# A fused transformer program: the second layer's memory keys and values, the residual's normalised tiles, and unread products, in other places

**Profiler page.** How to read it: one execution, slowest core, us unless ns; L and a number is a source line. 1 busy time by engine, 2 the same in 40 slices (tenths; PEclk the granted TensorE clock), 3 DMA queues, 4 the chain that set the end, 5 groups by cost and what they waited for, 6 DMA issues and landing times.

```text
span 2662.3 us, 39208 instructions
## 1 busy us (share of the span) xinstructions
PE 2424.7 (91%) x16572; PEld 2153.5 (81%) x16572; DVE 1462.2 (55%) x2489; ACT 1149.9 (43%) x2158; POOL 78.4 (3%) x56
## 2 busy tenths in 40 slices
PE   8987999899899897989997997899999899777999
PEld 8976888788899896979996755687787689767999
DVE  7776554455565554546647995533333522535665
ACT  5552222446455554545544353432232423434554
POOL 0012222000000000000000000000000000000000
PEclk9998999999999997999998997999999999988999
DMA  6423445444254451434441200222222222403444
GB/s 245 148 82 118 176 175 181 168 159 143 95 188 153 159 184 50 160 126 146 171 169 70 96 0 32 76 83 87 95 81 100 97 95 96 158 0 115 161 171 140
DMA packets 49311, 329.38 MB, mean 124 GB/s; under 512 B 5360, under 2 KB 6512, under 8 KB 15344
## 3 DMA queue, kind: packets, MB, share of 16 engines
q1 hardware_dynamic: 46944, 320.19, 33.9%
q10 hardware_dynamic: 2192, 6.69, 0.7%
HBM read 325.80 MB, written 1.05 MB: 123 GB/s over the span
## 4 chain that ended last, share of the span: by engine, by line
PE 81%; DVE 12%; ACT 5%; issue 1%; DMA 0%; SPq 0%; ACTq 0%; DVEq 0%
PE psum L366 63%; DVE conv L2302 3%; PE psum L1497 2%; PE psum L924 2%; PE psum L1152 2%; PE psum L1141 2%; PE psum L1149 2%; DVE piece_lo L354 1%; PE psum L2392 1%; ACT piece_hi L332 1%; DVE rstd L1585 1%; DVE norm_tiles L1595 1%; PE psum L1488 1%; PE psum L1696 1%; PE psum L930 1%
## 5 line engine op out<-in xcount | busy, mean ns | idle before, releaser
L354 DVE TENSOR_TENSOR piece_lo<-ring,piece_hi 128x512 fp32r<-128x512 f32 (+1 forms) x1100 | 712.9, 652 | 815.6 <-ACT piece_hi L332 804.1
L332 ACT ACTIVATE piece_hi<-ring 128x512 fp32r<-128x512 f32 (+1 forms) x1100 | 654.2, 599 | 919.5 <-PE psum L366 909.9
L366 PE MATMUL psum<-modulated_hi,piece_hi 128*128 128x512 f32 (+1 forms) x1152 | 399.5, 347 | 40.3 <-DVE modulated_lo L1621 26.5
L366 PE MATMUL psum<-x_hi,piece_hi 128*128 128x256 f32 x1392 | 401.2, 288 | 27.6 <-DVE piece_lo L354 14.2
L366 PE MATMUL psum<-x_lo,piece_hi 128*128 128x256 f32 x1392 | 397.0, 285 | 0.0
L366 PE MATMUL psum<-modulated_lo,piece_hi 128*128 128x512 f32 (+1 forms) x1152 | 396.9, 345 | 0.0
L366 PE MATMUL psum<-x_hi,piece_lo 128*128 128x256 f32 x1392 | 396.9, 285 | 0.0
L366 PE MATMUL psum<-modulated_hi,piece_lo 128*128 128x512 f32 (+1 forms) x1152 | 396.6, 344 | 0.0
L366 PEld LDWEIGHTS psum<-x_hi,piece_hi 128*128 128x128 f32 x1392 | 269.5, 194 | 32.8 <-DVE piece_lo L354 16.5
L366 PEld LDWEIGHTS psum<-modulated_hi,piece_hi 128*128 128x128 f32 x1152 | 220.4, 191 | 74.3 <-issue 40.7
L366 PEld LDWEIGHTS psum<-x_lo,piece_hi 128*128 128x128 f32 x1392 | 269.6, 194 | 0.7 <-issue 0.5
(11 more groups left out here) (393 smaller groups left out, 3779.3 us busy)
## 6 DMA issues: line engine op xcount, KB each, us to landing
ring<-in_w_ada SPq DMA_DIRECT2D x48, 1024.0 KB, 4.8
ring<-in_w SPq DMA_DIRECT2D x44, 1024.0 KB, 4.8
ring<-in_gu SPq DMA_DIRECT2D x44, 1024.0 KB, 4.8
ring<-in_w_ret SPq DMA_DIRECT2D x24, 1024.0 KB, 4.8
ring<-in_w_in SPq DMA_DIRECT2D x23, 1024.0 KB, 4.8
ring<-in_w SPq DMA_DIRECT2D x32, 704.0 KB, 4.0
ring<-in_down SPq DMA_DIRECT2D x32, 704.0 KB, 4.0
ring<-in_w_kv SPq DMA_DIRECT2D x16, 1024.0 KB, 4.8
```

What stands on the lines that cost most here:

```text
L332: act.activation(k.piece_hi[p % PIECES][:, 0:hi - lo], k.ring[s % RING][:, lo:hi], ACT.Copy).then_inc(*m.up("piece_hi"))
L354: dve.tensor_tensor(k.piece_lo[p % PIECES][:, 0:hi - lo], k.ring[s % RING][:, lo:hi], k.piece_hi[p % PIECES][:, 0:hi - lo].bitcast(F32), A ...
L366: ins = pe.matmul(out, l, r, start=start and q == 0, stop=stop and q == 2)
```

**Starting point.**

| | before |
|---|---|
| device time, median of 3 (lowest to highest) | 2661.6 us (2660.42 to 2666.8) |
| the profiled execution's own time | 2663.8 us |
| its span in the trace | 2662.3 us |
| PE busy | 2424.7 us (91%) |
| DVE busy | 1462.2 us (55%) |
| ACT busy | 1149.9 us (43%) |
| mean granted TensorE clock | 0.96 |
| PE in the chain that ended last | 81% |

**Computes.**

```python
def _layer_norm(x, g, b):
...
def _memory_cross_attention(x, mem, wq, wkv, wo):
    bsz, s, _ = x.shape
    m = mem.shape[1]
    q = (x @ wq).reshape(bsz, s, XATTN_HEADS, XATTN_HEAD_DIM)
    k, v = jnp.split(mem @ wkv, 2, axis=-1)
...
    sc = jnp.einsum("bshd,bmhd->bhsm", q, k).astype(F32) * XATTN_HEAD_DIM ** -0.5
    p = jax.nn.softmax(sc, axis=-1).astype(v.dtype)
    o = jnp.einsum("bhsm,bmhd->bshd", p, v).reshape(bsz, s, D_MODEL)
    return o @ wo

def _swiglu(x, w13, w2):
    gate, up = jnp.split(x @ w13, 2, axis=-1)
    return (jax.nn.silu(gate) * up) @ w2
```

**Change tried.** The norm class gets a list of slabs to run beside it (`between`). Layer 1's keys and values no longer stand whole beside `ln_m1`: three slabs go beside `ln_x0`, two beside `ln_f0`, three stay beside `ln_m1`. `ln_m0` keeps its eight with another interleaving. The residual's eight tiles are no longer written ahead of the next linear's pieces but between them, in all the norms of the first block that feed a linear; the feed-forward network's early Silu instruction on a constant goes. `pe_warm` issues full-float32 products of 512 columns whose results nobody reads: 10, 2 and 4 in the RWKV mixer, 5 and 13 in retention, and after every norm without slabs beside it, 2 (6 where the norm has 512 columns).

```diff
@@ -122,7 +123,7 @@
-M_MK, M_MV = ([Matrix(f"w_kv{l}", 4, row0=r) for l in range(2)] for r in (0, 4))
+M_KV = [[Matrix("w_kv0", n, row0=r) for r, n in ((0, 4), (4, 4))], [Matrix("w_kv1", n, row0=r) for r, n in ((0, 3), (3, 1), (4, 1), (5, 3))]]
@@ -261,7 +262,7 @@
-        self.behind_of = behind_of
+        self.behind_of = [f"{behind_of}.out{r}" for r in range(4)] if isinstance(behind_of, str) else behind_of
@@ -407,7 +408,8 @@
-def pe_slab(k, L, j):
+def pe_slab(k, L, j, ops=iter(())):
     pe, m = k.pe, k.m
     by = 2 if j == 0 and L.by_tiles else 1
     for part in range(0, PARTS, by):
@@ -421,9 +423,16 @@
             elif L.behind_of:
-                pe.wait_ge(*m.at(f"{L.behind_of}.out{r}"))
+                pe.wait_ge(*m.at(L.behind_of[r]))
         ins = pe_tiles(k, L, part // 2) if by == 2 else pe_piece(k, L, j, part)
         ins.then_inc(*m.up("piece_used", by=by))
+        next(ops, None)
+def pe_warm(k, n, bank=7):
+    for _ in range(n):
+        k.pe.matmul(k.bank(bank), k.cc("ident"), k.con[:, 0:512], start=True, stop=True)
@@ -435,10 +444,12 @@
-def act_linear(k, L, take=None):
+def act_linear(k, L, take=None, ops=iter(())):
     for j in range(L.m.slabs):
-        act_round(k, ahead(k, L.first + j))
+        for part in range(PARTS):
+            act_piece(k, PARTS * ahead(k, L.first + j) + part)
+            next(ops, None)
@@ -1047,6 +1058,8 @@
         ins.then_inc(*m.up("rwkv_pe", "rwkv.kk_norm"))
+        pe.wait_ge(*m.at("rwkv.bv7"))
+        pe_warm(k, 10, 6)
@@ -1324,6 +1337,7 @@
             self.heads_of(self.CS, h, f"rwkv.ym{h}")
+        pe_warm(k, 2, 3)
         pe_slab(k, self.A, 0)
@@ -1335,6 +1349,8 @@
         pe_slab(k, self.A, 3)
+        pe.wait_ge(*m.at("mixa.out0"))
+        pe_warm(k, 4, 0)
@@ -1516,7 +1533,53 @@
+    def pe_between(self):
+        for g in range(self.done_behind, len(self.groups)):
+            self.pe_mean(g)
+        yield
+        yield
+        yield
+        for u in range(4):
+            self.pe_var(u)
+            if u % 2:
+                yield
+    def act_between(self):
+        yield
+        for us in ((0, 1), (2,), (3,)):
+            for u in us:
+                self.act_square(u)
+            yield
+        yield
+        self.act_root()
+        for t in range(DT):
+            self.act_high(t)
+            yield
+    def dve_between(self):
+        for us in ((0, 1), (2,), (3,)):
+            for u in us:
+                self.dve_centre(u)
+            yield
+        yield
+        yield
+        self.dve_reciprocal()
+        for t in range(DT):
+            self.dve_scale(t)
+            if t:
+                self.low(t - 1)
+            yield
+        self.low(DT - 1)
     def pe(self):
+        if self.between:
+            ops = self.pe_between()
+            for L, j, _ in self.between:
+                pe_slab(self.k, L, j, ops)
+            in_turn(ops)
+            return
         if self.centre:
@@ -1525,6 +1588,7 @@
                 self.pe_var(u)
+        pe_warm(self.k, 2 if self.n == T else 6)
@@ -1560,6 +1624,18 @@
         act.activation(k.eps[:, 3:4], k.eps[:, 2:3], ACT.Sqrt)
+        if self.between:
+            act_piece(k, PARTS * self.between[0][0].first + PARTS - 1)
+            first, self.outs = self.act_between(), self.act_outs()
+            ops = in_row(first, self.outs)
+            for L, j, take in self.between:
+                for part in range(PARTS):
+                    act_piece(k, PARTS * ahead(k, L.first + j) + part)
+                    next(ops, None)
+                act.wait_ge(m.sem("piece_used"), L.last_piece(j))
+                take(j)
+            in_turn(first)
+            return
@@ -1569,9 +1645,19 @@
         if self.dst and not self.silu:
-            for t in range(DT):
-                self.act_out(t)
-        m.name(f"{nm}.act", "norm_act")
+            self.outs = self.act_outs()
+            if not self.split:
+                in_turn(self.outs)
+        else:
+            m.name(f"{nm}.act", "norm_act")
+    def act_outs(self):
+        for t in range(DT):
+            self.act_out(t)
+            if t == DT - 1:
+                self.k.m.name(f"{self.name}.act", "norm_act")
+            yield
@@ -1597,6 +1683,16 @@
         k, m, dve, n, nm = self.k, self.k.m, self.k.dve, self.n, self.name
+        if self.between:
+            dve_rest(k, self.between[0][0].first)
+            ops = self.dve_between()
+            for L, j, _ in self.between:
+                for part in range(PARTS):
+                    dve_piece(k, PARTS * ahead(k, L.first + j) + part)
+                    next(ops, None)
+            in_turn(ops)
+            m.name(f"{nm}.dve", "norm_dve")
+            return
@@ -1641,21 +1737,10 @@
-        self.MK = Linear(k, f"{nm}.mk", M_MK[layer], feature(mem.Mx, T), T, ready=["mem.lo"], behind_of=source)
-        self.MV = Linear(k, f"{nm}.mv", M_MV[layer], feature(mem.Mx, T), T, kind="tokens", behind_of=f"{nm}.mk")
-        self.XQ = Linear(k, f"{nm}.xq", M_XQ[layer], feature(split, T), T, ready=norm.ready, behind_of=f"{nm}.mv")
-        self.slots = [(L, j) for L in (self.MK, self.MV) for j in range(4)]
+        self.XQ = Linear(k, f"{nm}.xq", M_XQ[layer], feature(split, T), T, ready=norm.ready, behind_of=source)
         k, m, pe, nm = self.k, self.k.m, self.k.pe, self.nm
-        for slot, (L, j) in enumerate(self.slots):
-            pe_slab(k, L, j)
-            if slot == 0:
-                for g in range(self.norm.done_behind, 4):
-                    self.norm.pe_mean(g)
-            if slot in (1, 2):
-                self.norm.pe_var(2 * slot - 2)
-                self.norm.pe_var(2 * slot - 1)
         for j in range(4):
@@ -1699,23 +1784,7 @@
-        act_round(k, self.MK.first)
-        def take_k(r, res):
-            act.activation(at(self.mem.Kall, r, 512), res, ACT.Copy).then_inc(*m.up("out_act", f"{nm}.mk.out{r}"))
-        def take_v(r, res):
-            act.activation(tiles(self.mem.Vall[:, :], D)[:, :, r * 256:r * 256 + 256], tiles(res, 256), ACT.Copy).then_inc(*m.up("out_act", f"{nm}.mv.out{r}"))
-        act.activation(k.eps[:, 3:4], k.eps[:, 2:3], ACT.Sqrt)
-        for slot, (L, j) in enumerate(self.slots):
-            ops = self.act_norm(slot)
-            for part in range(PARTS):
-                act_piece(k, PARTS * (L.first + j + 1) + part)
-                next(ops, None)
-            in_turn(ops)
-            act.wait_ge(m.sem("piece_used"), L.last_piece(j))
-            (take_k, take_v)[slot // 4](j, L.result(j))
-        m.name(f"{self.norm.name}.act", "norm_act")
+        act_round(k, self.XQ.first)
@@ -1734,6 +1803,8 @@
     def act_beside(self, j):
+        if j < 2:
+            yield from itertools.islice(self.norm.outs, PARTS)
         if j > 1:
             yield
@@ -1757,54 +1828,9 @@
-    def act_norm(self, slot):
-        norm = self.norm
...
-        dve_rest(k, self.MK.first)
-        for slot, (L, j) in enumerate(self.slots):
-            ops = self.dve_norm(slot)
-            for part in range(PARTS):
-                dve_piece(k, PARTS * (L.first + j + 1) + part)
-                next(ops, None)
-            in_turn(ops)
-        m.name(f"{self.norm.name}.dve", "norm_dve")
+        dve_rest(k, self.XQ.first)
@@ -1850,10 +1876,10 @@
-    def __init__(self, k, name, m, x, n, hidden, gate, prod, ready=None, freed=()):
-        self.k, self.nm, self.n = k, name, n
+    def __init__(self, k, name, m, x, n, hidden, gate, prod, ready=None, freed=(), behind_of=None, norm=None):
+        self.k, self.nm, self.n, self.norm = k, name, n, norm
         self.h, self.gate, self.prod = hidden, gate, prod
-        self.L = Linear(k, name, m, x, n, out_by="dve", ready=ready, freed=freed)
+        self.L = Linear(k, name, m, x, n, out_by="dve", ready=ready, freed=freed, behind_of=behind_of)
@@ -1865,7 +1891,6 @@
         act_round(k, self.L.first)
-        act.activation(k.eps[:, 3:4], k.eps[:, 2:3], ACT.Silu)
@@ -1874,7 +1899,7 @@
-        act_linear(k, self.L, take)
+        act_linear(k, self.L, take, self.norm.outs if self.norm else iter(()))
@@ -1896,15 +1921,15 @@
-    def __init__(self, k, split, ready, freed):
-        self.k = k
+    def __init__(self, k, split, norm, behind_of):
+        self.k, self.norm = k, norm
...
-        self.LQ = Linear(k, "mo.q", M_Q, x, T, ready=ready, freed=freed)
+        self.LQ = Linear(k, "mo.q", M_Q, x, T, ready=norm.ready, behind_of=behind_of)
         self.LK = Linear(k, "mo.k", M_K, x, T, behind_of="mo.q")
         self.LV = Linear(k, "mo.v", M_V, x, T, kind="tokens", behind_of="mo.k")
@@ -1987,7 +2012,7 @@
-        act_linear(k, self.LQ, take_q)
+        act_linear(k, self.LQ, take_q, self.norm.outs)
         act_linear(k, self.LK, take_k)
@@ -2093,6 +2118,21 @@
+    def slabs(self, layer, i, source):
+        k, w = self.k, M_KV[layer][i]
+        keys = w.row0 < 4
```

(28 more changed lines are left out.)

**Effect.** Run time stayed within half a per cent, down by 0.48%.

| | before | after |
|---|---|---|
| device time, median (lowest to highest) | 2663.76 us (2660.42 to 2666.8, 5 runs) | 2651.0 us (2648.75 to 2651.91, 5 runs) |
| ratio, 95% interval | | 0.9952 [0.9938, 0.9966] |
| span in the trace | 2662.3 us | 2649.5 us |
| PE busy | 2424.7 us (91%) | 2472.5 us (93%) |
| mean granted clock | 0.96 | 0.970 |

What follows compares the result with a forecast made beforehand. TensorE was taken to bound the kernel, idling in short gaps, so gains are idle time filled or clock restored: 9.6 + 2.5 + 7 - 3 + 3 + 1 + 3 + 5 + 5 = 33 us, giving 2628 us, between 2606 and 2648.

Steps and rivals of the forecast that it cites:

- Three slabs beside `ln_x0`: Three slabs, 16.8 us, cover the whole gap at `ln_x0`: 9.6 us of idle time, and an estimated 2.5 us of clock.
- Two slabs beside `ln_f0`: Two slabs, 11.2 us, cover most of the 8.7 us gap; the interleaved chain gets longer, so 7 us gained.
- `ln_m1` with three slabs for eight: `ln_m1` loses five slabs and keeps 16.8 us of cover: a new wait of about 3 us.
- `ln_x1`, where the residual's tiles went beside the pieces and the early Silu left: Tiles beside pieces take 3.29 us of ScalarE out of the way: 3 us; early Silu with its table load: 1 us.
- Ten products in the RWKV wait: Ten products, 9.3 us, fit into the RWKV gap at clock 0.61; following matmuls run faster, an estimated 3 us.
- Thirteen at retention's end: Thirteen products, 12.1 us, just fill the gap at clock 0.66; following matmuls run faster, an estimated 5 us.
- All unread products together: Estimated 3 us in the RWKV gap, 5 us at retention's end, 5 us over all norms and other places.
- The strongest way to the other side: Half-clock unread products (24 and 19 us), late arrivals at norms and a long `ln_m1` chain give 2672 us; slower 0.03.

**Why the direction was right and the size was wrong.**

The forecast was 2628 us, a gain of 33 us (range 2606 to 2648); the kernel took 2651.0 us, a gain of 12.8 us. What bounds it was read rightly (TensorE's short gaps and its clock), and the idle time around the norms was there to be had. Two steps failed. One took slabs beside a norm to cost their matmuls and hardly more: a gain of 7 us was counted at `ln_f0` and no loss at `ln_m0`, where the stages gave 0.7 us and lost 3.8 us. The other priced the unread products at 13 us, where they brought about 4 us.

The main cause is a loop: in the new interleaving ScalarE cuts the high part of a normalised tile ahead of the high part of the next weight piece, VectorE cuts the piece's low part ahead of the next scaling, and each of the four waits for the one before. One turn takes 2.19 us for a piece that TensorE uses in 1.40 us. This slowed all four norms with slabs beside them. One empty step in ScalarE's order, which puts each high part one piece later and changes no work, brought the kernel from a ratio of 0.9952 [0.9938, 0.9966] to 0.9858 [0.9839, 0.9877] of the kernel before: 25 us, at 2627.16 us. At most 8.5 us of it are clock, and up to 3.4 of these are falls that need not come from the loop.

That 2627 us is so near to the forecast of 2628 us is luck. Without the loop the four norms gave more than was forecast for them (18.9, 5.6, 2.6 and 2.6 us at `ln_x0`, `ln_f0`, `ln_m0` and `ln_m1`, for 12, 7, 0 and a loss of 3), and the unread products gave 9 us less than the forecast had.

Point by point:

- Three slabs beside `ln_x0`, forecast 12 us with the clock: 10.5 us for the stage as it was, in which the residual's tiles beside the pieces are contained; 18.9 us without the loop (205.4 to 186.5 us).
- Two slabs beside `ln_f0`, forecast 7 us: 0.7 us. The chain from the last sum to the first matmul on normalised tiles grew from 9.9 to 19.0 us and took nearly all of the 11.2 us of cover. Most of this is not the loop, without which the chain is still 17.8 us long: the variance's sums stand between the slabs' matmuls in TensorE's order, and 60 of these, 7.1 us, are in the chain. With the two slabs taken away from `ln_f0` the stage lost 11.9 us for their 11.2 us of matmuls, but 2.4 us of that are one fall of the clock that the same code does not show in two other kernels' traces. Without the loop the stage is 5.6 us shorter than before, 4.2 of them by the slabs.
- `ln_m1` with three slabs for eight, forecast a new wait of 3 us for want of cover: a wait of 3.2 us came and 3.2 us were lost, but for another reason. With five slabs the stage was no better (55.2 against 54.2 us, less the matmuls of the two more), and with three slabs and no loop PE does not wait there and it is 2.6 us better than with eight before.
- `ln_m0`, forecast nothing: 3.8 us lost to the loop, seven waits for pieces of up to 1.0 us; the stage ahead of it won 2.4 us, at an unbroken clock, which is not sure: with five slabs at `ln_m1` the same code took 3.0 us longer there, with 6.8 us at half clock.
- `ln_x1`, where the residual's tiles went beside the pieces and the early Silu left: forecast 4 us and a little clock, 5.5 us with the second feed-forward. The table load that was to go with the Silu did not: both kernels load tables twice around this norm and 40 times in all.
- Ten products in the RWKV wait, forecast 3 us: nothing, +0.1 us. They lasted 8.7 us (0.87 us each, where 0.93 was forecast) and ended at 199.2 us, 10.5 us before the real products began, and the clock was at half again (0.52 from 202 to 216 us). That more products reach the gain is shown: twenty ended 1.5 us before the real products, the clock stayed at 1.00, and these products took 3.1 us less.
- Thirteen at retention's end, forecast 5 us: the whole stage gave 1.3 us. The price was read off a mean clock of 0.66 over 20 us in which PE was idle for half; of its real work only 4.4 us ran at half clock (until 2414 us of the trace), so 2.2 us was all that a full clock could return there.
- All unread products together, forecast 13 us: without them the kernel takes 2656.47 us, ratio 0.9968 [0.9956, 0.9981], so they bring about 4 us, with intervals that just overlap. What they gave, 4.1, 3.8 and 3.8 us in three places (ahead of `ln_m0`, in the convolution, at retention's output), they partly gave back in the second block's first feed-forward, where the clock fell behind waits of 2.9 and 3.3 us at which it did not fall before (+5.3 us). These waits are of one length in all six kernels that were traced; the clock fell there in the four that issue the products and not in the two that don't. Why the products, issued some 120 us and more ahead, decide it was not isolated. The Trainium skill, TensorE: Matmul & The Clock Gate, in "Part 1: The HAM clock gate (the "warmup" mystery)", says that the window over which activity is watched is free-running and does not reset when a kernel starts, so that the point at which the clock changes depends on where in the window the first matmul lands. Equal waits with and without a fall fit that, and no run here moved a wait against the window alone.

The strongest way to the other side, unread products that run at half clock and come late for real work, did not show: the ten took 8.7 us, the thirteen at retention's end 11.3 us (2389.3 to 2400.6 us) of a wait that lasted until 2402.6 us. What did run at half clock was real work: the variance's products in `ln_x1` took 6.74 us instead of the 3.73 us of before.

**What to carry to other kernels.**

When work of two engines is interleaved beside a third, write down one turn for each engine in its own order and look for a circle: a release that goes A to B and back to A within one turn makes the turn as long as the sum. Shift one engine's part by one turn, so that it works on what the other finished last time; here one empty step was worth twice the whole change. Look also at what a chain waits for in TensorE's own order once slabs stand inside it. Price lost clock only by the busy time of real work at the low clock, and fill a wait with unread products to near its end or not at all: those that ended 10.5 us early brought nothing. When two traces of kernels are compared, take off what differs in stages whose code is the same: of 5.4 us that seemed to come from twenty products, 2.4 were there before they could act.

**What the runs showed of the hardware that was not expected.**

- Ten unread products kept the granted clock at 1.00 from 190 to 202 us, and from 202 to 216 us it was 0.52, hardly more than the 0.51 of the kernel without them; 10.5 us after the last of them nothing of their effect was left. Where unread products ended 1.5 us (twenty in this wait) or 1.9 us (thirteen at retention's end) before the real ones, those ran at a granted clock of 1.00.
- Equal waits of PE, 2.9 and 3.3 us, were followed by a granted clock of 1.00 or by a fall to half (1.2 instead of 2.4 GHz) for 3.4 or 6.8 us, depending on the kernel; with one such fall a stage was 1.5 to 2.6 us longer.
- Runs of one and the same kernel spread over up to 14 us (2641.96 to 2656.3 us for the kernel with five slabs at `ln_m1`, at a mean granted clock of 0.976 in the fastest and 0.970 in the slowest), while those of the changed kernel stayed within 3.2 us over five runs.
